# Attention outputs split straight from the transpose banks, and raw weight tiles of the last stage in the keys' old memory

## What was changed

The intermediate `o_lat` is gone. At every block ScalarE now writes `ol_hi` directly from the transpose bank with the gain, and VectorE computes bank times gain minus `ol_hi` into `ol_lo`; it is VectorE that then frees the bank. The four pair splits, the late split and the waits on them are removed. `ol_hi` takes the memory of `o_lat`, and `ol_lo` that of the four raw places of before. The raw tiles of the last stage (`uv`, `mo`, `wo`) get eight places of their own, `raw_f`, in the memory of the transposed keys, so that each of the first eight is loaded only when the last score product is done. The preparation of the two `uv` tiles moves to turns 1 and 2 of the last block on ScalarE, and behind the `lo` split of turns 2 and 3 on VectorE.

```diff
@@ -227,14 +227,16 @@
 DEEP = 2 * RAW
 DEEP_TO = TILE_AT[("w1", KQ + 5 * KD + 2)]
 RAW_PLACE, RAW_TURN, RAW_BEFORE = {}, {}, {}
-_held, _turn = {}, [0] * DEEP
+RAW_F = 8
+FINAL = TILE_AT[W_TILES[W_FINAL]]
+_held, _turn = {}, [0] * (DEEP + RAW_F)
 for _s in range(FIRST, len(TILES)):
-    _p = (_s - FIRST) % (DEEP if _s < DEEP_TO else RAW)
+    _p = DEEP + (_s - FINAL) % RAW_F if _s >= FINAL else (_s - FIRST) % (DEEP if _s < DEEP_TO else RAW)
     RAW_PLACE[_s], RAW_TURN[_s], RAW_BEFORE[_s] = _p, _turn[_p], _held.get(_p)
     _held[_p] = _s
     _turn[_p] += 1
 
-DEEP_LAST = max(W_AT[TILES[_s]] for _s in range(FIRST, DEEP_TO) if RAW_PLACE[_s] >= RAW and TILES[_s] in W_AT)
+DEEP_LAST = max(W_AT[TILES[_s]] for _s in range(FIRST, DEEP_TO) if RAW <= RAW_PLACE[_s] and TILES[_s] in W_AT)
 
 ROTARY = {}
 for _kind, _i, _ in UNITS:
@@ -255,8 +257,6 @@
     return slice(i * P, i * P + n), slice(i * D, i * D + KD * n), n
 
 
-OL_PAIRS = [[], [0], [1], [2, 3]]
-OL_EARLY = SB - 2
 F_EARLY = 2
 
 
@@ -371,6 +371,7 @@
         inverse = at("inverse", 8, [SB])
         R = 13.5625
         raw_a = at("raw", R, [RAW, 1024])
+        ol_lo = at("ol_lo", R, [KL, HEADS, OWN], F32R)
         R += 16
         w_hi = at("w_hi", R, [RING, 1024], F32R)
         w_lo = at("w_lo", R + 12, [RING, 1024], F32R)
@@ -394,7 +395,7 @@
         raw_b = at("raw_b", R, [RAW, 1024])
         qd_hi = at("qd_hi", R, [HEADS, OWN], F32R)
         qd_lo = at("qd_lo", R + 8, [HEADS, OWN], F32R)
-        o_lat = at("o_lat", R, [KL, HEADS, SB, RUN])
+        ol_hi = at("ol_hi", R, [KL, HEADS, OWN], F32R)
         R += 16
 
         x_raw = [at(f"x_raw{n}", R + 4 * n, [1024]) for n in range(4)]
@@ -454,8 +455,7 @@
         kr_hi = at("kr_hi", R + 64, [SEQ], F32R)
         kr_lo = at("kr_lo", R + 72, [SEQ], F32R)
 
-        ol_hi = at("ol_hi", R, [KL, HEADS, OWN], F32R)
-        ol_lo = at("ol_lo", R + 16, [KL, HEADS, OWN], F32R)
+        raw_f = at("raw_f", R, [RAW_F, 1024])
         o_g = at("o_g", R + 32, [HEADS, OWN])
         o_hi = at("o_hi", R + 40, [HEADS, OWN], F32R)
         o_lo = at("o_lo", R + 48, [HEADS, OWN], F32R)
@@ -609,6 +608,8 @@
         def raw_tile(s):
 
             place = RAW_PLACE[s]
+            if place >= DEEP:
+                return raw_f[:, place - DEEP, :]
             return raw_a[:, place, :] if place < RAW else raw_b[:, place - RAW, :]
 
         def tile_in(eng, t):
@@ -665,6 +666,8 @@
                         sp.wait_ge(stat_done, before[1] + 1)
                     else:
                         sp.wait_ge(wlo, W_AT[before] - FIRST + 1)
+                elif place >= DEEP:
+                    sp.wait_ge(s_full, len(CHUNK_N))
                 n = {"gate": 2 * KD + i}.get(kind, i)
                 sp.dma_start(raw_tile(s)[:, 0:tile_width(t)], source[kind][n]).then_inc(raw_in[place], 16)
 
@@ -734,18 +737,11 @@
 
             return eng.tensor_tensor(out_, x, hi.bitcast(F32), ALU.subtract)
 
-        def latents(heads, late):
-
-            blocks = slice(OL_EARLY, SB) if late else slice(0, OL_EARLY)
-            cols = slice(blocks.start * RUN, blocks.stop * RUN)
-            return (o_lat[:, :, heads, blocks].rearrange("p a h b r -> p a h (b r)"),
-                    ol_hi[:, :, heads, cols], ol_lo[:, :, heads, cols])
-
-        def latents_low(eng, heads, part, signal):
-
-            x, hi, lo = latents(heads, part == HEADS // 2)
-            eng.wait_ge(ol_hi_r, part + 1)
-            subtract(eng, lo, x, hi).then_inc(signal, 1)
+        def out_columns(x, a, b):
+            return x[:, a, :, b * RUN:(b + 1) * RUN]
+
+        def turned_out(k, a):
+            return psum[:, 4 + k % 2, a * P:(a + 1) * P].rearrange("p (h r) -> p h r", r=RUN)
 
         def two_heads(pair):
             return slice(2 * pair, 2 * pair + 2)
@@ -1018,33 +1014,18 @@
                     if len(A_UNITS[u]) == 1:
 
                         exponentials(u, i + EXP_AHEAD, i + EXP_AHEAD + 1)
-                    if u == len(A_UNITS) - 1:
-
-                        act.wait_ge(s_full, len(CHUNK_N))
-                        early = TURNS["out", u - 1, OL_EARLY - 1]
-                        act.wait_ge(t_free[early % 2], early // 2 + 1)
-                        for pair in OL_PAIRS[i]:
-                            x, hi, _ = latents(two_heads(pair), False)
-                            act.activation(hi, x, ACT.Copy).then_inc(ol_hi_r, 1)
-                        if i == HEADS // 2 - 1:
-                            for f in range(F_EARLY):
-                                prepare(W_TILES[W_FINAL + f])
+                    if u == len(A_UNITS) - 1 and 1 <= i <= F_EARLY:
+                        prepare(W_TILES[W_FINAL + i - 1])
                 elif what == "out":
                     k = TURNS[what, u, i]
                     act.wait_ge(t_full, k + 1)
                     for a in range(KL):
-                        ins = act.activation(o_lat[:, a, :, i, :],
-                                             psum[:, 4 + k % 2, a * P:(a + 1) * P].rearrange("p (h r) -> p h r", r=RUN),
-                                             ACT.Copy, scale=k_gain[:, a:a + 1])
-                    ins.then_inc(t_free[k % 2], 1)
+                        act.activation(out_columns(ol_hi, a, i), turned_out(k, a), ACT.Copy,
+                                       scale=k_gain[:, a:a + 1]).then_inc(ol_hi_r, 1)
                 elif what == "softmax" and u + 1 < len(A_UNITS):
                     exponentials(u + 1, 0, EXP_AHEAD if len(A_UNITS[u + 1]) == 1 else len(CHUNKS[u + 1]))
 
 
-            act.wait_ge(pv_done, len(SEGMENTS))
-            act.wait_ge(t_free[(len(TURNS) - 1) % 2], (len(TURNS) + 1) // 2)
-            x, hi, _ = latents(slice(0, HEADS), True)
-            act.activation(hi, x, ACT.Copy).then_inc(ol_hi_r, 1)
             for f in range(F_EARLY, 4):
                 prepare(W_TILES[W_FINAL + f])
             for h in range(HEADS):
@@ -1426,13 +1407,19 @@
                     w = P * len(GROUPS[u][i])
                     dve.wait_ge(pt_hi_r, g + 1)
                     subtract(dve, pt_lo[:, g % 3, 0:w], psum[:, 4 + k % 2, 0:w], pt_hi[:, g % 3, 0:w]).then_inc(t_free[k % 2], 1)
-                    if u == len(A_UNITS) - 1:
-                        for pair in OL_PAIRS[i]:
-                            latents_low(dve, two_heads(pair), pair, ol_lo_r)
+                    if u == len(A_UNITS) - 1 and i >= len(GROUPS[u]) - F_EARLY:
+                        prepare(W_TILES[W_FINAL + i - len(GROUPS[u]) + F_EARLY])
                 elif what == "sum":
                     for b, j, _ in GROUPS[u][i]:
                         if j == b:
                             normalise(b)
+                elif what == "out":
+                    k = TURNS[what, u, i]
+                    dve.wait_ge(ol_hi_r, KL * i + KL)
+                    for a in range(KL):
+                        ins = dve.scalar_tensor_tensor(out=out_columns(ol_lo, a, i), in0=turned_out(k, a), scalar=k_gain[:, a:a + 1],
+                                                       in1=out_columns(ol_hi, a, i).bitcast(F32), op0=ALU.mult, op1=ALU.subtract)
+                    ins.then_inc(t_free[k % 2], 1)
 
 
             def gated_low(h):
@@ -1443,10 +1430,6 @@
                 dve.wait_ge(f_full, h + 1)
                 dve.tensor_tensor(o_g[:, h, :], psum[:, h % 4, 0:OWN], zgate[:, h, :], ALU.mult).then_inc(f_free[h % 4], 1)
 
-            for f in range(F_EARLY):
-                prepare(W_TILES[W_FINAL + f])
-            latents_low(dve, slice(0, HEADS // 2), HEADS // 2, ol_lo_r)
-            latents_low(dve, slice(HEADS // 2, HEADS), HEADS // 2, ol_lo_r)
             for h in range(HEADS):
                 gated(h)
                 if h in (1, 3):
@@ -1704,8 +1687,6 @@
             for h in range(HEADS):
                 j = W_FINAL + h // 4
                 split_ready(j)
-                if h in (0, HEADS // 2):
-                    pe.wait_ge(ol_lo_r, HEADS // 2 + 1 + h // (HEADS // 2))
                 if h >= 4:
                     pe.wait_ge(f_free[h % 4], h // 4)
                 for a in range(KL):
```

More of the change, by code:

```diff
@@ L465, in build @@
         e_t = at("e_t", R + 32, [HEADS, OWN])
-        sq_o = at("sq_o", R, [2, CH])
+        sq_o = at("sq_o", R + 32, [2, CH])
         m_a_d = nc.dram_tensor("m_a_d", (P, KD, OWN), F32)
@@ L480, in build @@
         pos_in = sem("pos_in")
-        raw_in = sems("raw_in", DEEP)
+        raw_in = sems("raw_in", DEEP + RAW_F)
         ada_in = sems("ada_in", ADA_RAW)
@@ L554, in build @@
         ol_hi_r = sem("ol_hi_r")
-        ol_lo_r = sem("ol_lo_r")
         f_full = sem("f_full")
```

## What the kernel has to compute

```python
# SEQ 2048, D_MODEL 1024, 8 heads, Q_LORA 384, KV_LORA 256, QK_NOPE 128, QK_ROPE 64, V_HEAD 128
h = rms_norm(x, g_pre) * (1 + scale) + shift
proj = h @ w_in        # conv v, b, c, z | q latent | kv latent | rope key | mla z | gate a | gate b
y_a = short_conv_branch(a_v, a_b, a_c, a_z, conv_w, w_conv_out)
q  = (rms_norm(q_lat, g_q) @ w_uq)              # 8 heads, 128 + 64 wide
kv = (rms_norm(kv_lat, g_kv) @ w_ukv)           # per head: k_nope 128, v 128
o  = causal_softmax(q_nope @ k_nope.T + q_pe @ k_pe.T) @ v
y_b = (o * silu(b_z)) @ w_mla_out
m = sigmoid(gate_a) * y_a + sigmoid(gate_b) * y_b
x = x + gate * rms_norm(m @ w_out, g_post)
```

## Where the time went without the edit

| what | value |
|---|---|
| time, median of 3 runs | 529.94 us (529.54 to 531.38) |
| profiled execution, its own time | 528.61 us |
| span of its slowest core (core 0) | 526.8 us (all cores 524.2 to 526.8) |
| TensorE matmul busy | 494.9 us, 94% |
| VectorE busy | 355.1 us, 67% |
| ScalarE busy | 287.0 us, 54% |
| HBM read | 83.02 MB over the span |

### Its profile

One profiled execution on the slowest core, in us unless ns is written; L12 is line 12 of the kernel. 1 busy time (PEld: TensorE's weight loads), 2 busy tenths in 40 slices (PEclk: granted clock), 3 DMA queues, 4 the chain that ended last, 5 costly groups with the idle time before them and its releaser, 6 DMA issues.

```text
span 526.8 us, 9040 instructions; the slowest of 8 cores (524.2 to 526.8 us)
## 1 busy us (share of the span) xinstructions
PE 494.9 (94%) x3512; PEld 461.7 (88%) x3512; DVE 355.1 (67%) x640; ACT 287.0 (54%) x557; POOL 37.9 (7%) x52
## 2 busy tenths in 40 slices
PE   3998998999999999999999998989999999979995
PEld 1568998999999999999999997879889898879974
DVE  1559889688787868699867774635444444687665
ACT  2346493846645566656998664343433344754362
POOL 1000060000000000089300000000000000000000
PEclk9999999999999999999999998999999999979999
DMA  7999974995999999144875960000000000444732
GB/s 219 331 330 317 326 244 140 259 288 180 274 284 267 288 272 312 42 126 135 219 237 169 253 185 0 1 1 1 1 2 1 0 1 1 159 129 152 240 121 80
DMA packets 24370, 86.75 MB, mean 165 GB/s; under 512 B 2950, under 2 KB 3207, under 8 KB 23816
## 3 DMA queue, kind: packets, MB, share of 16 engines
q1 hardware_dynamic: 24328, 86.17, 53.3%
HBM read 83.02 MB, written 3.15 MB: 164 GB/s over the span
## 4 chain that ended last, share of the span: by engine, by line
PE 65%; DVE 14%; DMA 7%; ACT 6%; issue 4%; SPq 3%; DVEq 0%; ACTq 0%
PE psum L1508 19%; PE psum L1509 18%; PE psum L1510 18%; DMA raw_b<-in_xt 4%; DVE w_lo L735 3%; DMA raw<-in_xt 3%; PE psum L1676 3%; ACT f_hi L835 2%; DVE ang L1197 2%; DVE f_lo L735 2%; PE psum L1660 2%; PE psum L1662 2%; ACT w_hi L835 1%; DVE qt_lo L1380 1%; SPq L648 1%
## 5 line engine op out<-in xcount | busy, mean ns | idle before, releaser
L1508 PE MATMUL psum<-h_lo,w_hi 128*128 128x256 f32 (+1 forms) x472 | 136.0, 288 | 1.7 <-DVE w_lo L735 1.7
L1509 PE MATMUL psum<-h_hi,w_lo 128*128 128x256 f32 (+1 forms) x472 | 134.8, 286 | 0.0
L1510 PE MATMUL psum<-h_hi,w_hi 128*128 128x256 f32 (+1 forms) x472 | 134.1, 284 | 0.0
L1508 PEld LDWEIGHTS psum<-h_lo,w_hi 128*128 128x128 f32 x472 | 89.1, 189 | 2.6 <-issue 2.5
L735 DVE TENSOR_TENSOR w_lo<-raw,w_hi 128x1024 fp32r<-128x1024 f32 (+1 forms) x58 | 74.3, 1282 | 24.7 <-ACT w_hi L835 24.4
L1509 PEld LDWEIGHTS psum<-h_hi,w_lo 128*128 128x128 f32 x472 | 89.0, 189 | 0.0
L1510 PEld LDWEIGHTS psum<-h_hi,w_hi 128*128 128x128 f32 x472 | 88.8, 188 | 0.0
L835 ACT ACTIVATE w_hi<-raw 128x1024 fp32r<-128x1024 f32 (+1 forms) x58 | 60.2, 1038 | 13.0 <-PE psum L1510 8.5
L1393 DVE TENSOR_REDUCE row_max<-psum 128x1 f32<-128x512 f32 (+3 forms) x40 | 24.5, 611 | 54.2 <-PE psum L1662 33.4
L1017 ACT ACTIVATE pt_hi<-psum 128x512 fp32r<-128x512 f32 (+3 forms) x38 | 21.0, 554 | 55.3 <-PE psum L1676 55.3
L1508 PE MATMUL psum<-kn_lo,pt_hi 128*128 128x256 f32 x136 | 41.4, 304 | 1.9 <-DVE pt_lo L735 1.0
(11 more groups left out here) (261 smaller groups left out, 1169.1 us busy)
## 6 DMA issues: line engine op xcount, KB each, us to landing
raw<-in_w SPq DMA_DIRECT2D x45, 512.0 KB, 5.6
raw_b<-in_w SPq DMA_DIRECT2D x22, 512.0 KB, 5.9
ada_raw<-in_wada SPq DMA_DIRECT2D x16, 512.0 KB, 17.3
raw<-in_xall SPq DMA_DIRECT2D x10, 512.0 KB, 6.1
raw<-in_mo SPq DMA_DIRECT2D x8, 512.0 KB, 4.3
raw<-in_wo SPq DMA_DIRECT2D x8, 512.0 KB, 3.5
raw<-in_xt SPq DMA_DIRECT2D x7, 512.0 KB, 19.0
raw_b<-in_wada SPq DMA_DIRECT2D x6, 512.0 KB, 6.3
```

Source lines behind the costliest of these rows:

```text
L1508: pe.matmul(out_, a[0], b[1], start=start, stop=False)
L1509: pe.matmul(out_, a[1], b[0], start=False, stop=False)
L1510: return pe.matmul(out_, a[0], b[0], start=False, stop=stop)
```

## Timing with the edit

The edit hardly moved the run time (-0.3%).

The changed kernel takes 528.44 us (median of 7 runs, 528.08 to 529.43) against 529.94 us for the kernel before on the same chip. The ratio is 0.997, with a 95% interval of 0.9959 to 0.9982: faster by about 1.5 us, 0.3%.

What follows compares the result with a forecast made beforehand. TensorE was taken to bound the kernel on both sides of the hand-over. The two idle stretches were to save about 1.2 us and the clock 0.5 us, giving 528.3 us, range 526.2 to 530.3.

Steps and rivals of the forecast that it cites:

- That only the hand-over counts: TensorE is busy before and after, so relieving ScalarE and VectorE in the attention brings nothing; longer bank hold there counted nothing.
- The first idle stretch: TensorE's 1.37 us wait after the last sum; one uv split replaces two pair splits, normalisation about 0.5 us earlier.
- The second idle stretch: TensorE's 2.19 us wait before the first latent matmul; one ScalarE and one VectorE pair save 0.6 to 0.7 us.
- The clock: TensorE's clock of 0.50 behind the idle stretch; a shorter stretch spares 0.5 us on the slowest core, at most 2.
- The way to the other side: uv tiles landing 8 us behind their issue hold ScalarE back about 2.3 us: near 531.8 us; chance of slower 0.11.
- That the deeper raw places bring nothing: Deeper raw places for loading the last stage's tiles cost nothing and bring nothing on the path.

## Afterwards

### Why the prediction was right, and which of its terms were off

The forecast was 528.3 us, in a range of 526.2 to 530.3, with 0.46 for faster by over 0.3% and 0.43 for within 0.3%; the measured 528.44 us and ratio of 0.997 lie on that very bound. That the time agrees within 0.2 us is in part luck, since several terms were off and their errors point both ways.

**The main cause of the gain is that VectorE is free at the hand-over**, which is the stretch from the last score to the first product on the latents. The low parts of the outputs are now made block by block, 0.6 us each, mostly at times when VectorE waits for TensorE anyway. That takes four passes of 1.09 us out of the last block and lets VectorE's splits of the two `uv` weight tiles, 1.2 us each, be done before the last sum ends. The hand-over fell from 16.40 to 15.18 us on all cores, by 1.22 us. With these two splits put back behind the last normalisation and all else kept, 0.92 us of it were lost again.

**That only the hand-over counts: nearly right.** TensorE is busy all through the attention and the last stage, so what leaves VectorE and ScalarE there is worth nothing. But work that is added there can cost, and the prediction counted nothing for it. Its reason was that TensorE has other products to do before it needs the transpose bank, which VectorE now holds longer. The cost came by VectorE's queue instead: once in the attention, ahead of the tenth mask matmul, VectorE's new pair of passes stands before the low part of the probabilities that TensorE waits for. The stretch from the ninth to the tenth mask matmul took between 12.34 and 12.39 us with the old form and takes between 12.48 and 12.53 us on every core of every kernel with the new form at all blocks, so the term was about 0.15 us and not nothing.

**The first idle stretch, 0.5 us foreseen: 0.64 measured.** TensorE's wait for the normalised last block fell from 1.37 to 0.73 us, because VectorE no longer had 2.09 us of pair splits ahead of it. The direction and cause were right, the size was not worked out: one split of 1.2 us for 2.09 us is 0.9 us less. The gain is capped by TensorE's own last sum, which had ended 0.74 us before the normalisation began; now VectorE waits 0.45 us for it. With both `uv` splits ahead of the normalisation in place of one, the stretch rose to 1.45 us.

**The second idle stretch, 0.6 to 0.7 us foreseen: 0.53 measured (2.19 to 1.66 us).** The prediction counted a ScalarE pass saved together with a VectorE that has nothing ahead. It takes both. With only the last two blocks split directly and the order of VectorE's work as before, the stretch grew to 2.70 us: the saved pass was hidden behind 2.35 us of `uv` splits. With the direct split kept and the `uv` splits put back, it was 2.59 us. And in the kernel before, ScalarE's last pass ended only 0.25 us ahead of VectorE's late split, so a free VectorE alone could have given 0.25 us at most; this last point is read from the trace, and no run tried it. What the prediction left out are two costs of the direct form. TensorE waits for both passes (0.60 us) where four heads were released first (0.42 us). And the signal now comes to the first of three waits in a row in TensorE's program, 0.11 us each, so that 0.36 us pass from the end of the split to the first product where it was 0.15. Against that, the pair of passes took 0.60 us and not the 0.75 that was estimated.

**The clock, 0.5 us foreseen on the slowest core: right in kind, 0.28 us measured as the mean over cores.** Before, six of eight cores ran about 6.8 us at a granted clock of 0.50 behind the hand-over, and two about 3.4; after, six had 3.4 and two none. With needless products in the idle stretches no core fell to 0.50 there, and the last stage took 59.9 us in both kernels; that made the kernel before faster by a ratio of 0.9978, 1.2 us. But between 6.8 and 3.4 us at half clock the stage differs only by 0.1 to 0.2 us on most cores (61.2 against about 61.05), so the change gave back little of that cost, and the slowest core mostly still pays it. More than half of the 0.28 us comes from two cores at 59.9 to 60.1 us in place of one at 60.1, in a single execution of each kernel. The Trainium skill ("TensorE: Matmul & The Clock Gate", section "What's actually happening") puts it that "the default state is throttled, and activity releases the throttle"; the runs agree, with 0.50 on six of eight cores behind the shorter idle stretch and on none once it was filled.

**The way to the other side, late uv tiles: did not come, but was near.** The prediction allowed that the two `uv` tiles, now asked for only at the last score, might land too late for ScalarE. They landed 5.7 us (median) behind their issue on the slowest core, and 3.9 to 6.2 us on the eight cores. ScalarE takes the first 5.7 us after its issue (451.02 to 456.73 us), with no idle time before it. The hand-over was 15.17 to 15.19 us on all cores, which leaves no room for a late tile on any of them. The 531.8 us that the prediction gave for this case does not follow from its own 2.3 us of delay, which added to 528.3 give 530.6.

**That the deeper raw places bring nothing: right.** With four places the hand-over (15.17 us) and the last stage (about 61.1 us at part half clock, 59.9 at full) were the same.

### What to carry to other kernels

Where a bound engine changes stages, list what the helper engine has queued ahead of the one short operation that releases it, and move that work to times when the helper waits anyway; here four pair splits of 1.09 us left the last block, two uv splits took their time, and the gain was 1.2 us. Look at what the moved work stands before in its new place as well: here it cost 0.15 us once. A pass that is saved on one engine is worth nothing while the next engine in the chain is still busy, and it gets its worth when that engine comes free. A change of form that splits by another axis can lose the early release of the first half, and a signal that comes last had better meet the last of the waits in a row, not the first (this is read from the trace; no run changed the order of the waits). To see a gain of 0.2%, compare stretches between two marks that both kernels share, core by core, and not whole spans.

### What the runs showed of the hardware that was not expected

The cost of half clock behind the hand-over does not follow from how long it lasts. With none, the last stage took 59.8 to 60.1 us. Cores that held 0.50 for about 6.8 us took 61.1 to 61.5 us in every kernel. For cores that held it for about 3.4 us it mattered when the clock fell. Where it fell between 0.5 us ahead of the first latent product and 0.3 us behind it, the stage took 60.8 to 61.3 us; where it fell 0.7 to 0.8 us behind it, 60.5 to 60.7 (three cores); where it fell 1.3 to 1.4 us behind it, 60.1 to 60.4 (three cores).

The traces show where this comes from. VectorE gates the result of each head and splits it, and from the second head on it does so without a pause: it is busy for 5.00 of 5.00 us from 470 to 475 on the cores shown, before and after. On a core with no half clock its gate of the second head ends 2.1 us behind the first latent product and its last split of the eight heads 9.3 us behind; TensorE starts its product on the eighth head 0.05 us later. On core 0 of the kernel before, at half clock from the start, the two are 3.4 and 10.6 us, on core 1 of the kernel after 3.2 and 10.4, and on core 6 of the kernel before, where the clock fell 1.3 us behind the first product, 2.3 and 9.6. So half clock costs by what it delays the first two heads, and what it slows behind them is mostly hidden. This is read from the traces; no run changed VectorE's work there by itself.

A wait that TensorE's program has to pass costs time even when nothing holds it. Three waits in a row stand between VectorE's last split and the first latent product in the changed kernel, and they start 0.11 us apart: 0.36 us from the end of the split to the product. In the kernel before only the last wait was left, and it was 0.15 us.

Full DMA engines did not disturb a bound TensorE: from 480 to 490 us TensorE is busy 10.00 of 10.00 us with 85 matmuls at a DMA share of 0.63 before and 0.93 after, while the landing of a 512 KB tile went from 4.3 to 15.8 us.
